# Layer 1's dilated pairs: scores two pairs ahead and a third buffer of probabilities

**Profiler page.** One profiled execution on the slowest core, in us unless ns is written; L12 is line 12 of the kernel. 1 busy time (PEld: TensorE's weight loads), 2 busy tenths in 40 slices (PEclk: granted clock), 3 DMA queues, 4 the chain that ended last, 5 costly groups with the idle time before them and its releaser, 6 DMA issues.

```text
span 2220.2 us, 43049 instructions
## 1 busy us (share of the span) xinstructions
PE 2103.8 (95%) x17509; PEld 2003.5 (90%) x17509; DVE 1015.3 (46%) x1463; ACT 701.6 (32%) x869; POOL 336.8 (15%) x301
## 2 busy tenths in 40 slices
PE   6999999989868899999999999999997789999997
PEld 6999999968635899999999999999995579999997
DVE  7433333566895443333354333335533353333334
ACT  5332222431235333322243322224124443321232
POOL 2110011233222111001111100111511121100111
PEclk9999999989979999999999999999999989999998
DMA  6324423322552232332244234224236012223222
GB/s 222 121 91 141 154 92 106 108 64 65 193 167 76 85 138 83 139 124 94 73 140 152 94 109 147 90 98 173 87 110 231 8 60 93 90 86 109 80 74 74
DMA packets 60067, 246.57 MB, mean 111 GB/s; under 512 B 8642, under 2 KB 30538, under 8 KB 42930
## 3 DMA queue, kind: packets, MB, share of 16 engines
q1 hardware_dynamic: 58082, 212.31, 28.5%
q10 hardware_dynamic: 1872, 32.67, 4.0%
HBM read 234.67 MB, written 34.80 MB: 121 GB/s over the span
## 4 chain that ended last, share of the span: by engine, by line
PE 88%; DVE 6%; ACT 2%; issue 2%; SPq 1%; DMA 0%; ACTq 0%; POOL 0%; DVEq 0%; POOLq 0%
PE ps L556 81%; PE ps L768 1%; PE ps L787 1%; DVE tkw L1791 1%; PE ps L747 1%; DVE tk L1788 1%; ACT pbuf L1188 1%; PE ps L755 1%; ACT wh L1049 1%; DVE a_sc L1860 1%; PE ps L947 1%; SPq L397 0%; DVE wl L1329 0%; PE ps L987 0%; DVE pbuf L1555 0%
## 5 line engine op out<-in xcount | busy, mean ns | idle before, releaser
L556 PE MATMUL ps<-xh,wh 128*128 128x260 f32 x3296 | 666.2, 283 | 3.6 <-ACT wh L1049 2.0
L556 PE MATMUL ps<-xh,wl 128*128 128x260 f32 x3296 | 665.2, 283 | 0.0
L556 PE MATMUL ps<-xl,wh 128*128 128x260 f32 x3296 | 664.2, 283 | 0.0
L1329 DVE TENSOR_TENSOR wl<-raw,wh 128x2048 fp32r<-128x2048 f32 x181 | 420.9, 2325 | 321.3 <-ACT wh L1049 321.3
L556 PEld LDWEIGHTS ps<-xh,wh 128*128 128x128 f32 x3296 | 509.6, 189 | 4.1 <-DVE memv L1382 2.2
L556 PEld LDWEIGHTS ps<-xh,wl 128*128 128x128 f32 x3296 | 509.3, 189 | 0.0
L556 PEld LDWEIGHTS ps<-xl,wh 128*128 128x128 f32 x3296 | 507.9, 189 | 0.0
L1049 ACT ACTIVATE wh<-raw 128x2048 fp32r<-128x2048 f32 x181 | 344.9, 1906 | 348.0 <-PE ps L556 297.0
L556 PE MATMUL ps<-acth,wh 128*128 128x260 f32 x1600 | 324.1, 284 | 10.0 <-DVE actl L1878 7.6
L556 PE MATMUL ps<-actl,wh 128*128 128x260 f32 x1600 | 324.4, 284 | 0.0
L556 PE MATMUL ps<-acth,wl 128*128 128x260 f32 x1600 | 323.4, 284 | 0.0
(11 more groups left out here) (264 smaller groups left out, 1612.3 us busy)
## 6 DMA issues: line engine op xcount, KB each, us to landing
raw<-in_w_ffn_in SPq DMA_DIRECT2D x88, 1024.0 KB, 4.9
raw<-in_w_ffn_out SPq DMA_DIRECT2D x32, 768.0 KB, 4.3
raw<-in_w_ffn_out SPq DMA_DIRECT2D x32, 640.0 KB, 3.9
raw<-in_w_in_b SPq DMA_DIRECT2D x10, 1024.0 KB, 5.0
raw<-in_w_in_a SPq DMA_DIRECT2D x9, 1024.0 KB, 4.9
out_state<-in_state ACTq DMA_DIRECT2D x8, 1022.0 KB, 6.8
ring_w<-in_kpool SPq DMA_DIRECT2D x48, 128.0 KB, 2.4
raw<-in_w_mem SPq DMA_DIRECT2D x4, 1024.0 KB, 7.1
```

The costliest lines, as they stand in the source:

```text
L556: mm = pe.matmul(o, w(kt), moving, start=(kt == 0 and i == 0), stop=(kt == nk - 1 and i == 2))
L1329: dve.tensor_tensor(wl[:, n % 2, :], raw[:, n % 2, :], wh[:, n % 2, :].bitcast(F32), ALU.subtract)\
```

**Old kernel.**

| what | value |
|---|---|
| time, median of 3 runs | 2230.3 us (2225.42 to 2233.84) |
| profiled execution, its own time | 2222.14 us |
| its span | 2220.2 us |
| TensorE matmul busy | 2103.8 us (95%) |
| VectorE busy | 1015.3 us (46%) |
| ScalarE busy | 701.6 us (32%) |
| chain that ended last, by engine | PE 88%, DVE 6%, ACT 2%, issue 2% |

**Reference program.**

```python
def dilated_stats(q, sel, valid):
    s = jnp.einsum('bthd,btnhd->bthn', q, sel[:, :, :, 0]).astype(jnp.float32) * ATTN_SCALE
    s = jnp.where(valid[:, None, :], s, -jnp.inf)
    m = jnp.max(s, axis=-1, keepdims=True)
    e = jnp.exp(s - m)
    den = jnp.sum(e, axis=-1)
    o = jnp.einsum('bthn,btnhd->bthd', e, sel[:, :, :, 1].astype(jnp.float32)) / den[..., None]
    return o, m[..., 0], den

def combine_groups(stats):
    ...
    wgt = den * jnp.exp(m - jnp.max(m, axis=0, keepdims=True))
    return jnp.sum(wgt[..., None] * o, axis=0) / jnp.sum(wgt, axis=0)[..., None]
```

**Modification.** The wide pairs run their scores two pairs ahead instead of one. Their probabilities have three places, the third in columns of the arena that hold output tiles 4 to 7 in layer 0 and nothing in layer 1, which has four output tiles. The buffer of scores stays single. The order of the three engines' instructions follows from `ahead`: ScalarE makes the exponentials of pair k+1 ahead of the copies of pair k, where before it made them behind.

```diff
-        pbuf = placed("pbuf", [P, 3072], F32, X_AT)
+        pbuf = placed("pbuf", [P, 2 * KT * T], F32, X_AT)
...
-        ATTEND_AHEAD = {"mem": 2, "a": 2, "b": 1}
+        ATTEND_AHEAD = {"mem": 2, "a": 2, "b": 2}
+
+        WIDE_AT = [0, 1536, KT * T + 4 * T]
...
-                         p_at=[(u % 2) * 1536 + h * 768 if wide else (u % 3) * 1024 + h * 512 for h in range(2)],
+                         p_at=[WIDE_AT[u % 3] + h * 768 if wide else (u % 3) * 1024 + h * 512 for h in range(2)],
...
-                         p_range=((u % 2) * 1536, (u % 2) * 1536 + 1536) if wide else
+                         p_range=(WIDE_AT[u % 3], WIDE_AT[u % 3] + 1536) if wide else
```

**Effect.** The changed kernel takes 2205.2 us (median of 4 runs, 2203.61 to 2208.74), the kernel before 2231.74 us (median of 4 runs, 2225.42 to 2233.84, one run more than in the table above).

A forecast was written before the change was run, and what follows sets the result against it. TensorE was taken to bound the wide stage, the output products and the last FFN. Waits of 14.5 us plus 3 us of clock made 17.5 us of gain, so 2213 us, with 2206 to 2222 us as range.

The forecast's parts named there:

- the waits between pairs: Layer 1's eight dilated pairs: TensorE idles about 1.85 us at each of six changes of pair; this should vanish.
- ScalarE's longer piece: Between wide pairs: ScalarE's copy, two exponentials and copy, about 3.3 us, fit beside some 4.6 us of TensorE work.
- an issue piece: At a change of pair: 0.70 us on ScalarE between its copy and the end of the next pair's exponentials.
- the size of the waits: Wide stage: 11 us from six changes of pair and 3.7 us from the last, 14.5 us taken in total.
- the wait for the mask: At the first pair: its second scores wait for the first mask, so the first change gives slightly less.
- what the clock gives back: Wide stage's last ten microseconds, granted clock 0.67: a TensorE kept busy may get back 2 to 4 us.
- The other side: First copy behind two exponentials stalls TensorE, say 2.9 us at eight pairs: about 2236 us; slower was given 0.03.

The follow-up runs named there:

- The first filling: The kernel before with 10 unread identity matmuls ahead of each wide pair's first turn (24 at the first, 20 at the last): 2224.69 us, ratio 0.9967.

**Why the prediction was right in its mechanism and wrong in size.**

**The main cause.** In the kernel before, TensorE stood still at every change of wide pair until ScalarE, which had first to copy the last turned tiles of one pair, had made the exponentials of the next: 1.93 us at six pairs and 3.73 us at the last, where ScalarE also splits a weight in between. With 4.13 us ahead of the first pair, which has no copy before it, TensorE waited 19.4 us. After the change it waits 3.3 us in the stage of the eight wide pairs, and runs at a higher clock as well; the stage fell from 83.35 us to 61.72 us. With the exponentials put back behind the copies, and the scores still two pairs ahead and three places kept, the kernel took 2229.82 us and had no gain (ratio 0.9992, 0.9975 to 1.001). With the exponentials ahead of the copies but the scores only one pair ahead, TensorE waited 22.2 us and the stage took 90.8 us, against 83.35 and 87.67 us in two traces of the kernel before. So the gain is ScalarE's order, and the scores two ahead are what make it harmless.

**Right: the waits between pairs go, and ScalarE's longer piece is covered.** The forecast was that ScalarE's copy, two exponentials and copy fit beside TensorE's weighings, turns and scores. They did at all changes of pair but one, that into the seventh pair, where no scores were left to cover them and 0.5 us stayed. It read 0.70 us of the old wait as an issue piece; that was the first half of the exponentials, and the sum is the same.

**Nearly right: the size of the waits.** The prediction had 11 us for six changes of pair and 3.7 us for the last, 14.5 us in sum. The trace gives 6 x 1.93 + 3.73 = 15.3 us. Of the start it named the wait for the mask that would come, but not the wait that would go: 4.13 us ahead of the first pair's first turn went, and 2.8 us of waits for the mask came in its place. With the 0.5 us above this makes 19.4 - 3.3 = 16.1 us.

**Wrong: what the clock gives back.** The prediction put 2 to 4 us on it, 3 us in the sum, from the last ten microseconds of the stage, where the granted clock was 0.67; falls of the clock elsewhere in the stage it put at nothing. With the waits filled by matmuls that nobody reads and that left ScalarE's times as they were, the stage of before took 76.38 us at a clock of 1.00. Against that, the lower clock had cost the two traced executions of before 7.0 us (83.35 us) and 11.3 us (87.67 us). Of this, 3.1 and 5.8 us came behind the wait ahead of the last pair, so the stretch that was looked at was sized about right in the first trace; the other 3.9 and 5.5 us fell at the start and at some of the other changes of pair. The changed kernel still loses about 61.72 - 3.3 - (76.38 - 19.4) = 1.4 us, at its start. So in these two executions the clock's part was 5.6 to 9.9 us and not 3 us.

With the waits (16.1 us instead of 14.5) and this clock put right, the forecast of 2213 us becomes 2204.5 to 2208.8 us, and the measured 2205.2 us lies there; with the clock alone put right it would be 2206.1 to 2210.4 us. So the clock is the larger part of the shortfall, and the start's waits the smaller. The 0.8 us by which the time left the range of 2206 to 2222 us is less than the spread of the four runs (2203.61 to 2208.74 us); it is the gain, 22.8 to 30.4 us against 17.5 us, that shows the sum as too small. Waits and clock together are the difference of the stages, 21.6 to 26.0 us, which meets the lower half of that interval.

The granted clock has two levels in these traces, 1.00 (2.4 GHz) and 0.50 (1.2 GHz), and 0.82, 0.88 or 0.67 is a stretch with some of each; behind the wait of 3.73 us ahead of the last pair, 6.2 us were granted 0.50. The Trainium skill says the same of the levels ("TensorE: Matmul & The Clock Gate", section "What's actually happening"): the slow one is the default, and activity lifts it. Its section "A second HAM failure mode: psum-queue depth-cycling" tells of a bf16 kernel in which short pauses between groups of matmuls make the clock swing; the 0.82 and 0.88 of the two traces of before agree, against 1.00 with the pauses filled.

**Wrong in an experiment's forecast, by the same step.** With two places instead of three the kernel took 2217.48 us and kept some 14 us of the gain (8.5 to 22.1), where 18 to 23 us were expected. In its one trace the stage took 73.51 us, where 65 to 67 us were expected. Its waits rose by 6.3 us and TensorE's busy time by 5.6 us; only the waits had been counted.

**The other side did not come.** The prediction's way to be wrong was that the first copy of each pair, now behind two exponentials, would stall TensorE by more than the old wait. Such a stall is real where scores run one ahead (3.3 to 3.7 us at four pairs), and was 0.5 us once with scores two ahead.

**What stays open.** The profiled spans of before differ by 17 us, of which 13 us arise ahead of the stage, in code that the change does not touch. Of these, 9.2 us are TensorE's busy time on the same 13590 matmuls (1629.80 against 1638.99 us), which is clock; no run here says why it falls more in one execution than in another. How much of the 26.5 us would remain in a trace of a median execution of before stays open with it. The best estimate of the change's own work is the stage, 21.6 to 26.0 us.

**What to carry to other kernels.**

When two engines work by turns, look at the order in which the engine that is waited for holds its pieces: here one engine's instruction for the next item stood behind its last piece for the present one, and moving it ahead paid only once the work in front of it ran one item further ahead too. Cost a wait of TensorE by more than its length, and read the clock of the whole stage and not of its worst stretch: here 16.1 us of waits removed brought 5.6 to 9.9 us of clock with them. To tell the two apart, fill the waits with matmuls that nobody reads, short enough that the old releaser still ends every wait, and compare the stage, not the span.

**What the runs showed of the hardware.**

Waits of the same length do not always cost the same clock: the kernel before, traced twice, had the same 19.4 us of waits in the stage and a granted clock of 0.88 once and 0.82 once, and its stage took 83.35 and 87.67 us. What a single trace gives for the clock's share therefore holds for that execution. Equal waits of 1.93 us differ likewise within one trace: in the first, two of them were followed by 1.2 and 1.1 us of lost clock, and the others by none.

Waits of only 0.85 us at a pair, with one of 2.2 us and two of 1.95 and 1.15 us among them, still went with a clock of 0.88 over the 73.51 us of the one trace with two places of probabilities.

Matmuls of the 128x128 identity in f32 cost more than transposing ones of the same shape at a clock of 1.00: ten in a row kept TensorE busy 2.50 us and twenty 4.73 us, so 0.223 us for each further one (two records each), while four transposing ones took 0.59 us, 0.147 us each (one record each). The first filling had been sized by the second figure.
